# Three attentions that take two heads a step, on separate halves of the PE array

## The edit

A step takes a pair of heads. TensorE makes the logits of both heads one after the other, one on the upper and one on the lower 64 rows of the array, two pairs ahead; it takes the products of both with the values alternately, into the upper and lower 64 rows of one output. The two heads' probabilities are still turned one after the other through one buffer, with the side work between them. Logits are replaced in place by probabilities. VectorE scales both heads by one multiplication with two broadcast reciprocals, then copies out the pair before, takes selection and side work, and reads the logits of the pair two ahead.

```diff
-SELECT_LATE = ((NT - 1) * TOPK // 8 - 2 * SELECT_EARLY, (NT - 1) * AH)
+HEAD_PAIRS = [(m, p) for m in range(NT) for p in range(AH // 2)]
+SELECT_LATE = ((NT - 1) * TOPK // 8 - 2 * SELECT_EARLY, (NT - 1) * AH // 2 - 1)
...
-        logit = [tmp[0][:, i, :] for i in range(2)]
-        prob = [tmp[1][:, i, :] for i in range(2)]
-        probT = [tmp[2][:, i, :] for i in range(2)]
+        prob = [tmp[0], tmp[1]]
+        probT = tmp[2]
+        inverse = [small[:, 48 + 2 * i:50 + 2 * i] for i in range(2)]
...
             def attention(q, kof, vof, blocks, side, side_steps, indexed=False):
-                steps = [(m, h) for m in range(NT) for h in range(AH)]
-
                 def qk(i):
-                    m, h = steps[i]
-                    half = slice(HD * (h % 2), HD * (h % 2 + 1))
-                    if i >= 2:
+                    m, p = HEAD_PAIRS[i]
+                    if i >= 1:
                         pe.wait_ge(S.logit_done, t.up(S.logit_done))
                     b0, b1 = blocks(m)
-                    mm(X[i % 2][:, 0:(b1 - b0) * P], q[half, h // 2, m * P:(m + 1) * P], kof(h)[:, b0 * P:b1 * P],
-                       start=True, stop=True).then_inc(S.qk_done, 1)
+                    for e in range(2):
+                        ins = mm(X[e][:, 0:(b1 - b0) * P], q[HD * e:HD * (e + 1), p, m * P:(m + 1) * P],
+                                 kof(2 * p + e)[:, b0 * P:b1 * P], start=True, stop=True)
+                    ins.then_inc(S.qk_done, 1)
+
+                def turn_probs(i, e):
+                    b0, b1 = blocks(HEAD_PAIRS[i][0])
+                    if e or i > 0:
+                        pe.wait_ge(S.pt_read, t.up(S.pt_read))
+                    for b in range(b1 - b0):
+                        ins = nc.tensor.transpose(X[2][:, b * P:(b + 1) * P], prob[i % 2][:, e, b * P:(b + 1) * P], ident)
+                    ins.then_inc(S.pt_done, 1)
                 def pv(i):
-                    m, h = steps[i]
+                    m, p = HEAD_PAIRS[i]
                     b0, b1 = blocks(m)
-                    if h % 2 == 0 and i >= 2:
+                    if i > 0:
                         pe.wait_ge(S.pv_read, t.up(S.pv_read))
                     for b in range(b0, b1):
-                        ins = mm(X[3][HD * (h % 2):HD * (h % 2 + 1), 0:P], vof(h, b), probT[i % 2][:, (b - b0) * P:(b - b0 + 1) * P],
-                                 start=(b == b0), stop=(b == b1 - 1))
+                        for e in range(2):
+                            ins = mm(X[3][HD * e:HD * (e + 1), 0:P], vof(2 * p + e, b),
+                                     probT[:, e, (b - b0) * P:(b - b0 + 1) * P], start=(b == b0), stop=(b == b1 - 1))
                     ins.then_inc(S.pv_done, 1)
                 qk(0)
-                for i, (m, h) in enumerate(steps):
-                    if indexed and i == 0:
-                        index(NT - 1)
-                    if i + 1 < len(steps):
-                        qk(i + 1)
-                    take_on(side, share(side_steps[m], AH, h))
-                    if i > 0:
-                        pe.wait_ge(S.pt_read, t.up(S.pt_read))
+                qk(1)
+                if indexed:
+                    index(NT - 1)
+                for i, (m, p) in enumerate(HEAD_PAIRS):
                     pe.wait_ge(S.scaled, t.up(S.scaled))
-                    b0, b1 = blocks(m)
-                    for b in range(b1 - b0):
-                        ins = nc.tensor.transpose(X[2][:, b * P:(b + 1) * P], prob[i % 2][:, b * P:(b + 1) * P], ident)
-                    ins.then_inc(S.pt_done, 1)
+                    turn_probs(i, 0)
                     if i > 0:
                         pv(i - 1)
+                    take_on(side, share(side_steps[m], AH // 2, p))
+                    turn_probs(i, 1)
+                    if i + 2 < len(HEAD_PAIRS):
+                        qk(i + 2)
                 pe.wait_ge(S.pt_read, t.up(S.pt_read))
-                pv(len(steps) - 1)
+                pv(len(HEAD_PAIRS) - 1)
                 pe.wait_ge(S.pv_read, t.up(S.pv_read))
-                pe.wait_ge(S.logit_done, t.up(S.logit_done, 2))
+                pe.wait_ge(S.logit_done, t.up(S.logit_done))
                 finish(side)
...
             def attention(blocks, sink, side, side_steps):
-                steps = [(m, h) for m in range(NT) for h in range(AH)]
-
                 def exps(i):
-                    m, h = steps[i]
+                    m, p = HEAD_PAIRS[i]
                     kk = (blocks(m)[1] - blocks(m)[0]) * P
                     st = stat[:, 8 * (i % 2):8 * (i % 2) + 8]
                     act.wait_ge(S.logit_done, t.up(S.logit_done))
                     if sink:
                         act.wait_ge(S.negmax, t.up(S.negmax))
-                    if sink:
-                        fn(st[:, 3:4], sinks[:, h:h + 1], ACT.Exp, bias=st[:, 1:2])
-                    fn(prob[i % 2][:, 0:kk], logit[i % 2][:, 0:kk], ACT.Exp, bias=st[:, 1:2], scale=1.0 if sink else -1.0,
-                       accum_out=st[:, 2:3]).then_inc(S.prob_done, 1)
+                    for e in range(2):
+                        h = 2 * p + e
+                        if sink:
+                            fn(st[:, 6 + e:7 + e], sinks[:, h:h + 1], ACT.Exp, bias=st[:, 2 + e:3 + e], scale=-1.0)
+                        ins = fn(prob[i % 2][:, e, 0:kk], prob[i % 2][:, e, 0:kk], ACT.Exp, bias=st[:, 2 + e:3 + e],
+                                 scale=1.0 if sink else -1.0, accum_out=st[:, 4 + e:5 + e])
+                    ins.then_inc(S.prob_done, 1)
+
+                def copy_turned(i, e):
+                    kk = (blocks(HEAD_PAIRS[i][0])[1] - blocks(HEAD_PAIRS[i][0])[0]) * P
+                    act.wait_ge(S.pt_done, t.up(S.pt_done))
+                    if e == 0 and i > 0:
+                        act.wait_ge(S.pv_done, t.up(S.pv_done))
+                    nc.scalar.copy(probT[:, e, 0:kk], X[2][:, 0:kk]).then_inc(S.pt_read, 1)
                 exps(0)
-                for i, (m, h) in enumerate(steps):
-                    if not sink and i == 0:
-                        indexed(NT - 1)
-                    if i + 1 < len(steps):
+                if not sink:
+                    indexed(NT - 1)
+                for i, (m, p) in enumerate(HEAD_PAIRS):
+                    if i + 1 < len(HEAD_PAIRS):
                         exps(i + 1)
-                    take_on(side, share(side_steps[m], AH, h))
-                    kk = (blocks(m)[1] - blocks(m)[0]) * P
-                    act.wait_ge(S.pt_done, t.up(S.pt_done))
-                    nc.scalar.copy(probT[i % 2][:, 0:kk], X[2][:, 0:kk]).then_inc(S.pt_read, 1)
-                act.wait_ge(S.pv_read, t.up(S.pv_read, len(steps) // 2))
+                    copy_turned(i, 0)
+                    take_on(side, share(side_steps[m], AH // 2, p))
+                    copy_turned(i, 1)
+                t.up(S.pv_done)
+                act.wait_ge(S.pv_read, t.up(S.pv_read, len(HEAD_PAIRS)))
...
             def attention(blocks, sink, side, side_steps, selection=None):
-                steps = [(m, h) for m in range(NT) for h in range(AH)]
                 dst = sq if sink else aq
                 def front(i):
-                    m, h = steps[i]
+                    m, p = HEAD_PAIRS[i]
                     kk = (blocks(m)[1] - blocks(m)[0]) * P
                     st = stat[:, 8 * (i % 2):8 * (i % 2) + 8]
+                    logit = prob[i % 2]
+                    if i >= 2:
+                        dve.wait_ge(S.pt_done, t.up(S.pt_done, 2))
                     dve.wait_ge(S.qk_done, t.up(S.qk_done))
+                    for e in range(2):
+                        h = 2 * p + e
+                        if sink:
+                            ins = v.scalar_tensor_tensor(logit[:, e, 0:kk], dist[:, 2 * P - kk:2 * P], -SLOPES[h],
+                                                         X[e][:, 0:kk], ALU.mult, ALU.add)
+                        else:
+                            mask = hidden[:] if m == 0 else selected(m)
+                            ins = v.tensor_tensor_reduce(out=logit[:, e, 0:kk], in0=X[e][:, 0:kk], in1=mask, scale=1.0,
+                                                         scalar=-TAKEN, op0=ALU.add, op1=ALU.min,
+                                                         accum_out=st[:, 2 + e:3 + e])
+                    ins.then_inc(S.logit_done, 1)
                     if sink:
-                        v.scalar_tensor_tensor(logit[i % 2][:, 0:kk], dist[:, 2 * P - kk:2 * P], -SLOPES[h],
-                                                      X[i % 2][:, 0:kk], ALU.mult, ALU.add).then_inc(S.logit_done, 1)
                         dve.wait_ge(S.logit_done, t.up(S.logit_done))
-                        v.tensor_reduce(st[:, 0:1], logit[i % 2][:, 0:kk], AX, ALU.max).then_inc(S.dve_chain, 1)
+                        v.tensor_reduce(st[:, 0:2], logit[:, :, 0:kk], AX, ALU.max).then_inc(S.dve_chain, 1)
```

(51 more changed lines are left out.)

## The program it belongs to

```python
# window attention: 128 keys back, so 256 keys for each block of 128 queries
logits = jnp.where(valid[None, :, None, None], scores + alibi, -jnp.inf)
m = jnp.maximum(logits.max(axis=-1), sink)
p = jnp.exp(logits - m[..., None])
denom = p.sum(axis=-1) + jnp.exp(sink - m)
o = jnp.einsum('bnhgqk,bnkhd->bnqhgd', p, vw) / jnp.moveaxis(denom, 4, 2)[..., None]
...
# sparse attention, once in each of two layers: 128 best keys by the index score
_, idx = lax.top_k(score, topk)
...
logits = jnp.einsum('bqhd,bqkhd->bhqk', qb.astype(jnp.float32), k_sel) * scale
logits = jnp.where(valid[:, None], logits, -jnp.inf)
p = jax.nn.softmax(logits, axis=-1)
return jnp.einsum('bhqk,bqkhd->bqhd', p, v_sel).astype(q.dtype)
```

## The kernel as it stood

| what | value |
|---|---|
| median of 3 runs | 2846.5 us (2844.56 to 2849.0) |
| profiled execution, its own time | 2839.3 us |
| its span | 2837.5 us |
| TensorE (PE) busy | 2682.5 us, 95% |
| VectorE (DVE) busy | 1193.4 us, 42% |
| ScalarE (ACT) busy | 998.5 us, 35% |
| GpSimd (POOL) busy | 1076.1 us, 38% |
| chain that ended last | PE 79%, DVE 13%, ACT 6% |
| mean granted TensorE clock | 0.973 of full speed |

### Profiler output for the unedited kernel

One profiled execution on the slowest core, in us unless ns is written; L12 is line 12 of the kernel. 1 busy time (PEld: TensorE's weight loads), 2 busy tenths in 40 slices (PEclk: granted clock), 3 DMA queues, 4 the chain that ended last, 5 costly groups with the idle time before them and its releaser, 6 DMA issues.

```text
span 2837.5 us, 30250 instructions
## 1 busy us (share of the span) xinstructions
PE 2682.5 (95%) x12430; PEld 2163.7 (76%) x12430; DVE 1193.4 (42%) x2067; ACT 998.5 (35%) x1152; POOL 1076.1 (38%) x816
## 2 busy tenths in 40 slices
PE   6999999999999979898999999999989899999999
PEld 5887767878888767675687888888767568788887
DVE  5252454365423646667525111133666852521111
ACT  3423433343322545334324222234533432432121
POOL 3332332544544522212244544443221223544442
PEclk9999999999999989999999999999999899999999
DMA  4221212322322311111122323232111102223232
GB/s 148 73 76 60 81 54 74 104 90 89 104 89 93 100 59 32 45 60 45 30 89 92 101 94 99 95 98 75 45 45 51 54 30 83 95 90 104 90 104 74
DMA packets 206709, 221.05 MB, mean 78 GB/s; under 512 B 3714, under 2 KB 197468, under 8 KB 206444
## 3 DMA queue, kind: packets, MB, share of 16 engines
q1 hardware_dynamic: 206064, 218.97, 24.0%
q10 hardware_dynamic: 507, 0.15, 0.0%
HBM read 217.01 MB, written 2.10 MB: 77 GB/s over the span
## 4 chain that ended last, share of the span: by engine, by line
PE 79%; DVE 13%; ACT 6%; DMA 1%; issue 1%; DVEq 0%; SPq 0%; ACTq 0%
PE psum L441 69%; PE psum L664 2%; PE psum L673 2%; ACT wh L904 2%; PE psum L566 2%; DMA raw<-in_w_in 1%; DVE dec L1505 1%; PE psum L689 1%; DVE score L1822 1%; DVE top L1820 1%; DVE ul L1684 1%; DVE ul L1401 1%; DVE merged L1707 1%; ACT dec L1030 1%; DVE normed L1462 1%
## 5 line engine op out<-in xcount | busy, mean ns | idle before, releaser
L888 POOL TENSOR_TENSOR wl<-raw,wh 128x512 fp32r<-128x512 f32 x812 | 1075.9, 1358 | 1735.5 <-ACT wh L904 1735.5
L441 PE MATMUL psum<-uh,wh 128*128 128x512 f32 x2024 | 811.7, 401 | 17.6 <-DVE ul L1684 4.4
L441 PE MATMUL psum<-ul,wh 128*128 128x512 f32 x2024 | 797.5, 394 | 0.0
L441 PE MATMUL psum<-uh,wl 128*128 128x512 f32 x2024 | 796.6, 394 | 0.0
L904 ACT CAST wh<-raw 128x2048 fp32r<-128x2048 f32 (+1 forms) x206 | 386.8, 1879 | 318.0 <-DMA raw<-in_w_ffn_out 118.4
L441 PEld LDWEIGHTS psum<-uh,wh 128*128 128x128 f32 x2024 | 386.1, 191 | 118.5 <-issue 22.8
L441 PEld LDWEIGHTS psum<-uh,wl 128*128 128x128 f32 x2024 | 385.6, 191 | 82.6
L441 PEld LDWEIGHTS psum<-ul,wh 128*128 128x128 f32 x2024 | 386.0, 191 | 78.7 <-issue 1.9
L441 PE MATMUL psum<-fh,wh 128*128 128x512 f32 x528 | 205.4, 389 | 0.0
L441 PE MATMUL psum<-fl,wh 128*128 128x512 f32 x528 | 205.4, 389 | 0.0
L441 PE MATMUL psum<-fh,wl 128*128 128x512 f32 x528 | 205.4, 389 | 0.0
(11 more groups left out here) (310 smaller groups left out, 3452.6 us busy)
## 6 DMA issues: line engine op xcount, KB each, us to landing
raw<-in_w_in SPq DMA_DIRECT2D x78, 1024.0 KB, 5.3
raw<-in_w_ffn_in SPq DMA_DIRECT2D x44, 1024.0 KB, 5.1
raw<-in_w_up SPq DMA_DIRECT2D x22, 1024.0 KB, 5.1
raw<-in_w_ffn_out SPq DMA_DIRECT2D x16, 1024.0 KB, 5.1
raw<-in_w_down SPq DMA_DIRECT2D x8, 1024.0 KB, 5.0
raw<-in_w_out SPq DMA_DIRECT2D x8, 1024.0 KB, 5.1
raw<-in_w_ffn_out SPq DMA_DIRECT2D x8, 768.0 KB, 4.4
raw<-in_w_o SPq DMA_DIRECT2D x4, 1024.0 KB, 5.0
```

The costliest lines, as they stand in the source:

```text
L441: ins = mm(dst, x, y, start=first and i == 0, stop=last and i == len(todo) - 1)
L888: ins = nc.gpsimd.tensor_tensor(wl[p % 3][:, w], raw[p % 3][:, w], wh[p % 3][:, w].bitcast(F32), ALU.subtract)
```

## A guess before measuring

TensorE was taken to set the pace in all three attentions. New idle 130 plus clock 15, less 60 of work and 10 of old idle, gave +75 us: 2920 us, slower, range 2875 to 2970.

## On the chip

Run time went up by 2.5%.

With the change the kernel takes 2915.74 us (median of 4 runs, 2913.74 to 2925.43) against 2846.95 us (median of 4 as well, one execution more than above): slower by 68.8 us, a ratio of 1.0249 with a 95% interval of 1.023 to 1.0267. The profiled execution was the slowest of its four.

The account below looks back on a forecast made before the run.

Parts of the forecast that it names:

- The main cause: In the attentions, TensorE waits for VectorE to take pair i+2's logits, then scale i+1: 130 us new idle over 48 pairs.
- TensorE idle, new less old: In the three attentions: 130 us of new waits for the scaling, less perhaps 10 us of the old idle time.
- less TensorE work for pairs: Logits and value products of head pairs on separate array halves: up to 2.2 us saved a pair, about 60 us at most.
- lower granted clock: TensorE's repeated pauses lower its granted clock, already 0.94 in the sparse stretch: 15 us more.
- Idle time a pair: TensorE's wait per pair: an estimated 3.3 us at 512 columns, about 2 in narrower tiles, about 3 in the window.
- the 130 in the sum: New TensorE idle time in the three attentions, estimated at 130 us over 48 pairs.
- The halves: Two heads on separate array halves run at once, as four index products of 512 columns did within 1.33 us.
- The way to the other side: TensorE's tail mostly covers VectorE's work, leaving 0.5 us a pair; 60 us gained, about 2810 us; chance of faster 0.07.

## Looking back

### Why the prediction was right: the order cost more than the halves gave

**Outcome and range.** The forecast was 2920 us, slower, between 2875 and 2970; the kernel took 2915.74 us against 2846.95.

**The main cause, as predicted.** TensorE ends a step of the new loop with the logits of the pair two ahead and next needs the scaled probabilities of the following pair. VectorE, in its program order, reads those logits first and scales afterwards, although the exponentials that the scaling needs have long been there: in the wait read on the timeline they had ended 8.65 us before TensorE ran out of work. TensorE waited 108.5 us for the scaling, after 13.7 us before. With only these two steps of VectorE exchanged, so that it scales before it reads, the same kernel took 2809.39 us: 106 us less, and 36 us below the kernel before on that chip (2845.25 us). That exchange alone turns the change from 2.5% slower to 1.2% faster, so the order is the cause, not the pairing.

**The sum, term by term.** In the three attentions, from first logits to the split of the output, which took 424.8 us before and 500.5 after:

| term | predicted | measured |
|---|---|---|
| TensorE idle, new less old | 130 - 10 = +120 us | 138.5 - 35.4 = +103 us |
| less TensorE work for pairs | -60 us | 389.45 - 324.74 = -65 us, read with VectorE's two steps exchanged |
| lower granted clock | +15 us | 362.03 - 324.74 = +37 us |
| together | +75 us | +76 us |

The work term is read against the kernel in which VectorE scales before it reads (busy 324.74 us), whose granted clock in the three stretches (0.93, 0.90, 0.91) is near that of before (0.99, 0.90, 0.89); the clock term is the same instructions in the two orders. So -65 holds a little clock loss, and the split between the two is not exact, while their sum is. These are the profiled executions, of which the one after was the slowest of its four; between the medians it is +68.8 us. That the total came out so close is luck in part: two sizes were off in opposite ways, the idle time by 17 us too much, the clock by 22 too little.

**Idle time a pair.** About 2 us in narrow tiles, 3 in the window and 3.3 at the widest were estimated from VectorE's rows; over 48 pairs (24 narrow, 16 in the window, 8 at the widest) that adds up to some 122 us, so the 130 in the sum was generous. In the window the wait was 43.0 us over 14 waits, 3.1 each; in the two sparse attentions 32.1 and 33.3 us over 14 each, 2.3 and 2.4. The step was right; that 48 pairs would all wait was too many, 42 did. Of the 103 us of new idle time, 94.8 are waits for the scaling (108.5 less 13.7). The prediction had not seen that the single buffers also hold up the second pair's logits at the start of each sparse attention, but that added only 3.6 us.

**The clock.** This is the term that was mis-sized. The 15 us followed from no row; it measured 37. On the timeline one wait of 2.84 us is followed by side matmuls 0.43 us apart for some five microseconds, 0.23 us otherwise. In the window attention the granted clock fell from 0.99 to 0.84. The granted clock bears the size out: what it fell short of full speed, times the length, is an estimated 74 us over the three stretches (0.16 of 208.3, 0.15 of 146.9 and 0.13 of 145.3) and 33 us with VectorE's steps exchanged (0.07 of 159.0, 0.10 of 117.3 and 0.09 of 116.2). That is 41 us apart, some of it while TensorE stood still. The Trainium skill, "TensorE: Matmul & The Clock Gate", section "HAM oscillation — how this bites in real kernels", describes a kernel that waits for a transfer before each burst of matmuls, so that each burst starts slow. The trace agrees for most waits, here on another engine instead of a transfer; after one wait of 3.26 us the matmuls stayed at the higher level.

**The halves.** That two heads run at once was argued from the index products, and holds. A pair's logits at 512 columns took 1.13 us, one head's 1.12 before; a pair's products with the values over four blocks 1.09 us, the same as one head's. The Trainium skill, "TensorEngine Tiling (Array Packing)", section "When to Use Tiling", advises two row tiles for a contraction of 64 and two column tiles for 64 output rows; the trace agrees with both, by the times just given.

**The way to the other side.** I gave the faster outcome as about 2810 us, if TensorE's second turn and logits mostly covered VectorE's work on a pair. In this program they don't: 42 pairs waited 2.6 us each. With VectorE's two steps exchanged the kernel took 2809.39 us; there the scaling is covered, but by the whole step ahead of it and not by that tail, so the equal time is no proof of the sum behind it.

**The multiplication.** Scaling two heads at once is neither gain nor loss of note: with two multiplications in place of one the kernel took 2932.4 us, and the waits were 111.6 instead of 108.5 us.

### What to carry to other kernels

When work is grouped and prefetched deeper, write down for each engine the last thing it does in a step and the first thing it waits for in the next, and follow that wait through the other engine's program order: what stands between is paid in every step, however idle that engine is (VectorE was busy 60.93 of the window attention's 208.3 us here). Let the engine finish the older pair before it opens the newer one; here that was worth 106 us. And price a wait of TensorE with the slower clock behind it: here 71 us of waiting that an exchange of two steps removed carried 37 us of clock with it.

### What the runs showed that was not expected

Side work between two uses of one buffer covers the copy out of it. With TensorE's side work moved from between the two turns to behind the logits, the waits for the scaling fell from 108.5 to 41.9 us, but those for ScalarE's copy rose from 10.1 to 61.8, and the kernel still took 2897.18 us.

The halves of the array overlap even where one head's eight products with the values over four key blocks are all issued ahead of the other head's: the sixteen took 1.58 us, between the 1.09 us of the alternating order and twice that. So matmuls on separate halves need not start in program order. The kernel before shows it too: its program has both instructions of the first head's logits (line 664) ahead of the index products (line 705, on both halves), yet one of these started first:

```profile
1290.84 0.37 PE L664 MATMUL psum<-ak,aq 64*128 64x128 f32 x1
1290.85 0.69 PE L705 MATMUL psum<-ik,iq 64*128 64x512 f32 x1
1291.05 0.27 PE L664 MATMUL psum<-ak,aq 64*128 64x128 f32 x1
```

The clock was at its lower level after a wait of only 2.84 us, and the slow stretch behind it, 408.29 to 414.8 us, lasted longer than the wait.
